# Seven block products in place of eight in the up-projection of a gated convolutional FFN

## What was changed

The first four tile pairs are computed as before. For each of the other 18, the 256 x 1024 weights (two outputs by two halves of the input channels) and the tokens (two halves of the input channels by two halves of the tokens) are taken as 2 x 2 blocks, and the four output blocks are made from seven block products in place of eight (Winograd's form of Strassen's scheme). A product is 4 blocks of 128 input channels, three matmuls each, on 274 columns. The sums of token blocks are made once, during the first four pairs. Of the four sums of weight blocks two (`S1`, `S3`) are made by transfers on GpSimd's queue, a load and then a load with `accum_op=ALU.add` onto it; two (`S2`, `S4`) by VectorE. The seven weight pieces of 128 x 512 are split in high and low parts one by one. VectorE adds the products to the outputs at seven places of a step, and later products accumulate onto earlier ones in PSUM. The norm factor of `b` is no longer multiplied into the SiLU but into the output of the down-projection; that of `a` stays. The first tap moves to ScalarE for these 18 pairs. The splits of all 22 hidden tiles come at the end of the up-projection, since their buffers are in use until then. Many semaphores get a second use and a new name, and buffers are placed anew; both are left out here.

```diff
+        def load_piece(m, j):
+            f = FS + m
+            if j == A11:
+                src = up_piece(f, 0, 0)
+            elif j == A12:
+                src = up_piece(f, 0, 1)
+            else:
+                src = up_piece(f, 1, 1)
+            sp.dma_start(piece(pieceR, m, j)[:, :, :], src).then_inc(arrived(m, j, 1)[0], 16)
+        def up_pieces():
+            for m in range(STEPS):
+                if m < 2:
+                    ready(sp, ("ub", FS - 3 + 2 * m))
+                for j in (A11, A12, A22):
+                    if m >= 2:
+                        sp.wait_ge(S["value_or_piece_used"], product_of(m - 2, j))
+                    load_piece(m, j)
...
+        def product(m, j):
+            ab, c = bank_of(m), bank_c(m)
+            lower, upper = slice(0, FHALF), slice(FHALF, FT)
+            if j == A11:
+                out, first, x_hi, x_lo = ab[:, 0, 0:FHALF], True, xnH[:, 0:KH, lower], xnL[:, 0:KH, lower]
+                if m >= 2:
+                    pe.wait_ge(*took(m - 2, "c11"))
+                else:
+                    pe.wait_ge(g_freed[(turn[("dn", 0)] + m) % 2], (turn[("dn", 0)] + m) // 2)
+            elif j == S2:
+                out, first, x_hi, x_lo = ab[:, 1, 0:FHALF], True, t2_high, t2_low
+                if m == 0:
+                    pe.wait_ge(S["tile_split"], tokens_at("split", KH - 1))
+                if m >= 2:
+                    pe.wait_ge(*took(m - 2, "c21"))
+            elif j == A12:
+                out, first, x_hi, x_lo = ab[:, 0, 0:FHALF], False, xnH[:, KH:KM, lower], xnL[:, KH:KM, lower]
+                pe.wait_ge(S["counted_or_copied"], TOOK + 2 * m + 1)
+            elif j == S3:
+                out, first, x_hi, x_lo = ab[:, 1, 0:FHALF], False, t3_high, t3_low
+                pe.wait_ge(*took(m, "u2"))
+            elif j == S1:
+                out, first, x_hi, x_lo = c, True, xnH[:, 0:KH, upper], xnL[:, 0:KH, upper]
+                if m == 0:
+                    pe.wait_ge(S["tile_split"], tokens_at("split", KH))
+                    pe.wait_ge(S["y_nat"], KM)
+                if m >= 2:
+                    pe.wait_ge(*took(m - 2, "c12"))
+            elif j == A22:
+                out, first, x_hi, x_lo = ab[:, 1, 0:FHALF], False, t4_high, t4_low
+                pe.wait_ge(*took(m, "u3"))
+            else:
+                out, first, x_hi, x_lo = c, False, xnH[:, KH:KM, upper], xnL[:, KH:KM, upper]
+                pe.wait_ge(*took(m, "c22"))
+            pe.wait_ge(S["score_or_low"], product_of(m, j))
+            w_hi, w_lo = pieceH[j], piece(pieceL, m, j)
+            for k in range(KH):
+                pe.matmul(out, w_hi[:, k, :], x_hi[:, k, :], start=first and k == 0, stop=False, skip_group_check=True)
+                pe.matmul(out, w_hi[:, k, :], x_lo[:, k, :], start=False, stop=False, skip_group_check=True)
+                last = pe.matmul(out, w_lo[:, k, :], x_hi[:, k, :], start=False, stop=k == KH - 1, skip_group_check=True)
+            last.then_inc(S["value_or_piece_used"], 1)
+        for m in range(STEPS):
+            for j in range(7):
+                product(m, j)
...
+        pe.wait_ge(*took(STEPS - 2, "c21"))
+        out = begin(("dn", 0))
+        for f in range(NF):
+            k, block = f % HALF_F, NF + f // HALF_F
+            if k == 0:
+                pe.wait_ge(S["w_split"], split_turn(block))
+            pe.wait_ge(S["hw_split"], f + 1)
+            for i, (a, b) in enumerate(ffn_halves()):
+                last = three_passes(out[:, i, 0:b - a], fview(whi, block)[:, k, :], fview(wlo, block)[:, k, :], hfH[f][:, a:b], hfL[f][:, a:b],
+                                    f == 0, f == NF - 1)
+            if k == HALF_F - 1:
+                last.then_inc(g_ready if f == NF - 1 else S["dn_half"], 1)
+        state_rows(0)
+        for n in range(1, KM - 1):
...
-            step(dve.tensor_tensor(acv[f % 2][:, :], acv[f % 2][:, :], rt560[:, :], ALU.mult))
...
+        def token_sums(p):
+            dve.wait_ge(S["tile_high"], tokens_at("plain", p))
+            top_x, low_x = ytmp[2 * (p % 2)], ytmp[2 * (p % 2) + 1]
+            t1, t2, t3, t4 = [x[:, p, :] for x in (t1_plain, t2_plain, t3_plain, t4_plain)]
+            step(dve.tensor_tensor(t1, top_x[:, 0:FHALF], top_x[:, FHALF:], ALU.subtract))
+            step(dve.scalar_tensor_tensor(t2, low_x[:, FHALF:], -1.0, t1, ALU.mult, ALU.subtract))
+            step(dve.tensor_tensor(t3, low_x[:, FHALF:], top_x[:, FHALF:], ALU.subtract), free=True)
+            step(dve.scalar_tensor_tensor(t4, t2, -1.0, low_x[:, 0:FHALF], ALU.mult, ALU.subtract), S["tile_split"], free=True)
+        def token_lows(p):
+            dve.wait_ge(S["tile_high"], tokens_at("high", p))
+            for low, plain, high in ((t3_low, t3_plain, t3_high), (t2_low, t2_plain, t2_high), (t4_low, t4_plain, t4_high)):
+                last = dve.tensor_tensor(low[:, p, :], plain[:, p, :], high[:, p, :].bitcast(F32), ALU.subtract)
+            step(last, S["tile_split"], free=True)
+        def first_low():
+            dve.wait_ge(S["tile_high"], tokens_at("high", KH))
+            step(dve.tensor_tensor(xnL[:, 0:KH, FHALF:], t1_plain[:, :, :], xnH[:, 0:KH, FHALF:].bitcast(F32), ALU.subtract), S["tile_split"], free=True)
+        def second_sum(m):
+            dve.wait_ge(*arrived(m, S1, 2))
+            dve.wait_ge(*arrived(m, A11, 2))
+            step(dve.tensor_tensor(piece(pieceR, m, S2)[:, :, :], piece(pieceR, m, S1)[:, :, :], piece(pieceR, m, A11)[:, :, :], ALU.add), S["count_or_sum"], free=True)
+        def fourth_sum(m):
+            dve.wait_ge(S["count_or_sum"], SUMS + 2 * m + 1)
+            step(dve.tensor_tensor(piece(pieceR, m, S4)[:, :, :], piece(pieceR, m, S2)[:, :, :], piece(pieceR, m, A12)[:, :, :], ALU.add), S["count_or_sum"], free=True)
+        def low_piece(m, j):
+            dve.wait_ge(S["relu_or_high"], product_of(m, j))
+            step(dve.tensor_tensor(piece(pieceL, m, j)[:, :, :], piece(pieceR, m, j)[:, :, :], pieceH[j][:, :, :].bitcast(F32), ALU.subtract), S["score_or_low"], free=True)
+        def take_u2(m):
+            dve.wait_ge(S["value_or_piece_used"], product_of(m, S2))
+            dve.wait_ge(S["counted_or_copied"], TOOK + 2 * m + 1)
+            step(dve.tensor_tensor(u2[:, :], bank_of(m)[:, 1, 0:FHALF], p1_copy[m % 2][:, :], ALU.add), S["compare_or_take"], free=True)
+        def take_c11(m):
+            f = FS + m
+            dve.wait_ge(S["value_or_piece_used"], product_of(m, A12))
+            dve.wait_ge(S["ua_in"], 3 * (f - 1))
+            x, src = aext[f % 2], bank_of(m)
+            ext = x[:, AEXT:].rearrange("p (b e) -> p b e", b=DEC_BATCH)
+            dve.tensor_tensor(ext[:, :, FEXT:], src[:, 0, 0:NS].rearrange("p (b e) -> p b e", b=DEC_BATCH),
+                              rt560[:, 0:NS].rearrange("p (b e) -> p b e", b=DEC_BATCH), ALU.mult)
+            step(dve.tensor_tensor(x[:, 0:FHALF - NS], src[:, 0, NS:FHALF], rt560[:, NS:FHALF], ALU.mult), S["compare_or_take"], free=True)
+        def take_u3(m):
+            dve.wait_ge(S["value_or_piece_used"], product_of(m, S3))
+            step(dve.tensor_tensor(u3[:, :], bank_of(m)[:, 1, 0:FHALF], p1_copy[m % 2][:, :], ALU.add), S["compare_or_take"], free=True)
+        def take_c22(m):
+            dve.wait_ge(S["value_or_piece_used"], product_of(m, S1))
+            dve.wait_ge(*took(m, "u3"))
+            if m:
+                dve.wait_ge(S["hot_or_hidden"], DEC_BATCH + m)
+            step(dve.tensor_tensor(bval[:, FHALF:], bank_c(m), u3[:, :], ALU.add), S["compare_or_take"], free=True)
+        def take_c21(m):
+            dve.wait_ge(S["value_or_piece_used"], product_of(m, A22))
+            step(dve.tensor_tensor(bval[:, 0:FHALF], bank_of(m)[:, 1, 0:FHALF], p1_copy[m % 2][:, :], ALU.add), S["compare_or_take"], free=True)
+        def take_c12(m):
+            dve.wait_ge(S["value_or_piece_used"], product_of(m, S4))
+            dve.wait_ge(*took(m, "u2"))
+            step(dve.tensor_tensor(c12[:, :], bank_c(m), u2[:, :], ALU.add), S["compare_or_take"])
+            step(dve.tensor_tensor(aext[(FS + m) % 2][:, FHALF - NS:AEXT], c12[:, :], rt560[:, FHALF:], ALU.mult), S["compare_or_take"], free=True)
+        def taps(m):
+            x, w = aext[(FS + m) % 2], ffn_col[:, FS + m, :]
+            dve.wait_ge(S["counted_or_copied"], TOOK + 2 * m + 2)
+            step(dve.scalar_tensor_tensor(yext[:, :], x[:, 1:1 + OUT_W], w[:, 1:2], yext[:, :], ALU.mult, ALU.add))
+            step(dve.scalar_tensor_tensor(yext[:, :], x[:, 2:2 + OUT_W], w[:, 2:3], yext[:, :], ALU.mult, ALU.add), S["ua_conv"], free=True)
+        def gate_pieces(m):
+            dve.wait_ge(S["ua_silu"], FS + m + 1)
+            dve.wait_ge(*took(m, "c22"))
+            dve.wait_ge(*took(m, "c21"))
+            step(dve.scalar_tensor_tensor(hf[FS + m][:, :], bval[:, :], -1.0, acv[0][:, :], ALU.mult, ALU.mult), S["hot_or_hidden"], free=True)
...
+        for m in range(STEPS):
```

(200 more changed lines are left out.)

229 lines of the change are left out of this document (168 added, 61 removed).

## What the kernel has to compute

```python
xn2 = rms_norm(x, g_ffn)                 # 548 tokens here x 1024
up = xn2 @ w_up                          # w_up: 1024 x (2 * 2816)
a_up, b_up = up[..., :D_FF], up[..., D_FF:]
a_ext = jnp.concatenate([ffn_past, a_up], axis=1)
a_c = causal_dwconv(a_ext, fcw, fcb)     # three taps for each channel
x = x + (jax.nn.silu(a_c) * b_up) @ w_down
return x, ..., a_ext[:, -(FFN_CONV_W - 1):]
```

## Baseline

| what | value |
| --- | --- |
| median of 3 executions | 1184.63 us (1181.61 to 1184.64) |
| span of the profiled execution | 1218.6 us |
| TensorE busy, share of the span | 1112.9 us, 91% |
| VectorE busy | 773.0 us, 63% |
| ScalarE busy | 311.0 us, 26% |
| GpSimd busy | 176.6 us, 14% |
| the three matmul lines of the FFN and of the output projection (L1307, L1308, L1309), share of the chain that ended last | 12% each |
| bytes moved by DMA | 134.49 MB, 110 GB/s on average |

### Profiler output for the unedited kernel

One profiled execution on the slowest core, in us unless ns is written; L12 is line 12 of the kernel. 1 busy time (PEld: TensorE's weight loads), 2 busy tenths in 40 slices (PEclk: granted clock), 3 DMA queues, 4 the chain that ended last, 5 costly groups with the idle time before them and its releaser, 6 DMA issues.

```text
span 1218.6 us, 16828 instructions
## 1 busy us (share of the span) xinstructions
PE 1112.9 (91%) x6738; PEld 896.5 (74%) x6738; DVE 773.0 (63%) x1576; ACT 311.0 (26%) x634; POOL 176.6 (14%) x187
## 2 busy tenths in 40 slices
PE   5999999998889999966677799999999999999996
PEld 3658897763667743435345479999999999999996
DVE  5297997788879899888451154486666665552211
ACT  2111233122101234422122232432323222232220
POOL 0012110000011223156653400000000000001011
PEclk9999999999889999976667899999999999999999
DMA  9110640105044445256747433123232323133331
GB/s 309 46 69 6 216 149 1 69 1 176 32 171 129 150 163 173 81 160 209 224 143 234 121 80 104 35 70 99 76 98 76 98 77 98 55 88 98 90 106 35
DMA packets 109607, 134.49 MB, mean 110 GB/s; under 512 B 8081, under 2 KB 76588, under 8 KB 108484
## 3 DMA queue, kind: packets, MB, share of 16 engines
q1 hardware_dynamic: 90997, 76.67, 20.8%
q0 software_dynamic: 13184, 45.42, 12.0%
q10 hardware_dynamic: 5349, 11.34, 2.7%
HBM read 127.89 MB, written 5.51 MB: 109 GB/s over the span
## 4 chain that ended last, share of the span: by engine, by line
PE 75%; DVE 13%; issue 5%; ACT 4%; another core or an unknown queue 2%; DMA 1%; ACTq 0%; DVEq 0%
PE G L1307 12%; PE G L1308 12%; PE G L1309 12%; PE G L1017 8%; PE G L782 6%; PE G L802 6%; PE TB L1145 2%; ACT late L2291 2%; PE G L954 2%; DVE junk L1626 2%; PE UB L1242 2%; DVE ksel L1842 1%; PE UB L1133 1%; PE G L1112 1%
## 5 line engine op out<-in xcount | busy, mean ns | idle before, releaser
L1307 PE MATMUL G<-xnH,whi 128*128 128x274 f32 x704 | 205.2, 291 | 1.1 <-DVE aext L1998 0.7
L1308 PE MATMUL G<-xnL,whi 128*128 128x274 f32 x704 | 203.5, 289 | 0.0
L1309 PE MATMUL G<-xnH,wlo 128*128 128x274 f32 x704 | 202.9, 288 | 0.0
L1017 PE MATMUL G<-xnT,wring 128*128 128x280 f32 x512 | 142.3, 433 | 9.2 <-ACT sgb L2087 3.7
L1307 PEld LDWEIGHTS G<-xnH,whi 128*128 128x128 f32 x704 | 132.4, 188 | 1.8 <-issue 0.9
L1308 PEld LDWEIGHTS G<-xnL,whi 128*128 128x128 f32 x704 | 133.4, 189 | 0.0
L1309 PEld LDWEIGHTS G<-xnH,wlo 128*128 128x128 f32 x704 | 133.1, 189 | 0.0
L1017 PEld LDWEIGHTS G<-xnT,wring 128*128 128x128 f32 x512 | 101.1, 204 | 40.8 <-issue 7.8
L1929 DVE TENSOR_TENSOR wlo<-wraw,whi 128x2048 fp32r<-128x2048 f32 (+1 forms) x38 | 76.4, 2011 | 86.2 <-ACT whi L2462 85.5
L2602 POOL DMA_INDIRECT ksel<-in_cache_k_dram,gather_row x64 | 69.1, 1080 | 336.9 <-DVE gather_row L1794 176.0
L1307 PE MATMUL G<-hfH,whi 128*128 128x274 f32 x352 | 102.6, 292 | 0.0
(11 more groups left out here) (423 smaller groups left out, 2111.6 us busy)
## 6 DMA issues: line engine op xcount, KB each, us to landing
wraw<-in_w_up_dram SPq DMA_DIRECT2D x44, 512.0 KB, 5.1
wring<-in_w_in_dram SPq DMA_DIRECT2D x8, 2048.0 KB
wraw<-in_w_down_dram SPq DMA_DIRECT2D x16, 704.0 KB, 4.5
qB<-scr_q SPq DMA_DIRECT2D x32, 256.0 KB
wring<-in_w_in_dram ACTq DMA_DIRECT2D x3, 2048.0 KB
wring<-in_w_o_dram SPq DMA_DIRECT2D x2, 2048.0 KB
toep<-scr_toep SPq DMA_DIRECT2D x1, 2432.0 KB, 15.1
wqi<-in_w_in_dram SPq DMA_DIRECT2D x2, 1024.0 KB, 9.6
```

What stands on the lines that cost most here:

```text
L1017: last = pe.matmul(out[:, i, 0:b - a], w[:, j, c:c + P], x[:, j, a:b], start=(j == 0), stop=(j == depth - 1))
L1307: pe.matmul(out, w_hi, x_hi, start=start, stop=False)
L1308: pe.matmul(out, w_hi, x_lo, start=False, stop=False)
L1309: return pe.matmul(out, w_lo, x_hi, start=False, stop=stop)
```

## On the chip

New time over old: 1.0161, so slower.

The kernel became slower: 1200.68 us (1197.14 to 1204.56, 4 runs) against 1184.64 us (1181.61 to 1186.62, 4 runs) before, a ratio of 1.0161 with a 95% interval of 1.0134 to 1.0187. The loss is 16.0 us.

A forecast was written before the change was run, and what follows sets the result against it. VectorE as much as TensorE was to set an up-projection step of about 11.2 us; 18 times 0.9, or 16 us, gained, less 3 us for late splits and the end, gave 1171 us, range 1159 to 1193 us.

The forecast's parts named there:

- TensorE alone set the time before: Up-projection before the change: TensorE busy all 50.00 us, 396 matmuls of 126.3 ns, a step of 96 lasting 12.12 us.
- the 84 matmuls left in a step: Each of 18 changed up-projection steps: 84 matmuls at 126.3 ns, 10.61 us; 27 us gained if TensorE stayed the limit.
- VectorE would share the pace: Changed up-projection steps: VectorE's work priced at 10.2 to 12.2 us, step about 11.2 us, 16 us gained in all.
- the strongest way to the other side: GpSimd's queue: two chains a step of load, wait, adding load; if serial, some 15 us a step, kernel near 1235 us.
- the likeliest case: Changed up-projection steps: about 11.2 us, set by VectorE as much as TensorE, short TensorE waits for takes; 16 us gained.
- The row that was read as a load of 192 KB: GpSimd's queue: a 192 KB load taken to land after 2.7 us, with adding supposed to cost double.
- The 3 us taken off: Ahead of the down-projection and at the end: 22 late hidden splits and seven late scalings reduce the gain by 3 us.

## Review

### Why the prediction missed

The prediction was 1171 us, with a range of 1159 to 1193 us, and a gain; the kernel took 1200.68 us and lost 16.0 us. The main cause of the loss is the way in which GpSimd makes two of the weight sums: it issues a load, waits until it has landed, issues an adding load, and does the same for the second sum, one after the other on one queue. Each such chain takes 6.59 us in the trace, two take 13.2 us, and a step lasts 12.94 us on average where it lasted 12.12 before. With the two loads issued ahead of the two adds, and nothing else changed (below: the kernel with the paired loads), the kernel took 1165.29 us, 0.9868 (0.9843 to 0.9892) of the kernel before. With the waits kept and the adding loads made plain ones, which leaves the additions out, it took 1163.30 us. So the cause is the two together: a landing waited for in series that has an add ahead of it in its queue. A load directly behind an add lands 5.5 us after its issue (median), and one with no add directly ahead of it 3.5 us, in the kernel with the paired loads.

- That TensorE alone set the time before, and that the 84 matmuls left in a step would take 10.61 us, was right in kind: in the kernel with the paired loads a step takes 10.71 us, and TensorE has no wait from 826 to 990 us.
- That VectorE would share the pace and make a step of 11.2 us was mis-sized. VectorE's work was priced between 10.2 us (operations that overlap) and 12.2 us (operations that wait for each other), with the step in the middle. Added up again from the prediction's own figures (1.05 ns for each of some 8,200 elements, and 0.06 or 0.19 us for each of 20 operations) the bounds are 9.8 and 12.4 us, and the middle hardly moves. The low price holds: in the kernel with the paired loads VectorE is busy for 48.47 of 50 us, which is 10.4 us of a step of 10.71 us, and TensorE does not wait for it there. Its timeline (start, duration, line, operation) has the operations of 512 elements 0.60 to 0.61 us apart, though each is recorded with 0.68 or 0.69 us:

```profile
900.14 0.68 DVE L2254 TENSOR_TENSOR pieceL<-piece,pieceH 128x512 fp32r<-128x512 f32 x1
900.74 0.44 DVE L2295 TENSOR_TENSOR c<-TB,u 128x274 f32<-128x274 f32 x1
901.21 0.45 DVE L2296 TENSOR_TENSOR aext<-c,rt 128x274 f32<-128x274 f32 x1
901.57 0.68 DVE L2244 TENSOR_TENSOR piece<-piece,piece 128x512 f32<-128x512 f32 x1
902.17 0.69 DVE L2254 TENSOR_TENSOR pieceL<-piece,pieceH 128x512 fp32r<-128x512 f32 x1
902.78 0.69 DVE L2249 TENSOR_TENSOR piece<-piece,piece 128x512 f32<-128x512 f32 x1
```

  The exception is line 2296, which waits for line 2295 ahead of it and starts 0.47 us after it, where 0.44 us is recorded. The Trainium skill, on the page Perfetto Trace Analysis under Optimizing Scalar/DVE Operations, says that half of the overhead in an instruction's profiled duration overlaps with the next instruction. These rows agree: in each operation of 512 elements that the next one follows, 0.08 us of the recorded 0.68 or 0.69 us lies under the next.
- That the transfers would be the strongest way to the other side was right; their size was not. Some 15 us a step and 1235 us, a loss of 50 us, were named, and 12.94 us and a loss of 16.0 us were measured. The sum doesn't add up either: a landing of 2.7 us and an add of twice that, in two chains, are 16.2 us. And the add's price came in another way than was thought: GpSimd doesn't wait for the add to land, it issues the next load 0.77 us behind it, and that load lands late.
- The step that failed is the one that made a step of the likeliest case last about 11.2 us, set by VectorE and TensorE, with the transfers left out of it: it lasted 12.94 us, set by them. Their chains should have stood in the sum from the start, as an issue and a landing, twice a step, against 10.6 us for TensorE. The row that was read as a load of 192 KB is a store out of SBUF with no other transfer directly ahead of it, and landed after 2.7 us; a load of 256 KB behind an add lands after 5.5 us. With 2.7 us in place of 5.5 a chain of 6.59 us would be 3.8 us (an estimate from these numbers), and two would fit; as they are they don't.
- The Trainium skill, on the page DMA: Bandwidth & Descriptors under Anatomy of one DMA, gives a fixed 2.0 us and the bytes divided by 436 GB/s for a transfer on GpSimd's path, which for 256 KB is 2.6 us (an estimate from that page). The traces show 3.5 us for such a load without an add directly ahead of it and 5.5 us behind one: they differ from that estimate, and the measurement decides. The same page, under SWDGE vs HWDGE vs iDMA, gives plain transfers to SyncE or ScalarE and adding ones to GpSimd. With the first loads moved to SyncE's queue the kernel took 1166.69 us, but with all of them kept on GpSimd's queue in the paired order it took 1165.29 us, so no run here shows that the choice of queue matters once the wait is out of the way.
- The 3 us taken off for the late splits of the hidden tiles and for the end were too few. In the kernel with the paired loads, the waits of TensorE from the up-projection to the end (who waited for whom; us in total, times, longest) are these and two more, of 1.1 and 0.8 us, that have like ones of 0.6 and 0.7 us in the kernel before:

```profile
PE G L1531 <- DVE pieceL L2254: 4.0, 1, 4.0
PE G L1531 <- DVE u L2276: 1.6, 1, 1.6
PE G L1440 <- DVE wlo L2123: 1.4, 1, 1.4
PE G L1531 <- DVE u L2260: 1.3, 1, 1.3
PE TB L1531 <- DVE bval L2284: 1.1, 1, 1.1
```

  The first two products cost 4.0 and 1.3 us, which the prediction put at nothing: the low parts of the first weight pieces, and a take behind them, are only then ready. The last step and the first down-projection cost 1.6, 1.1 and 1.4 us, behind the splits of the hidden tiles and of the weights. Together that is 9.4 us. Of the 18 x (12.12 - 10.71) = 25.4 us that the products save, 17.1 us are left in the up-projection of that kernel (756.4 to 1010.6 us, 254.2 us against 271.3), and 17.5 us in the medians (1182.78 - 1165.29). In the change as it was made, the transfers take 34.0 us (288.2 - 254.2) from these 17.1, and the balance is the loss.

### What to carry to other kernels

Price a transfer that the program waits for as a period: issue, what stands ahead of it in its queue, and landing, times the number of such waits in a step, and set that against the step of the engine that should be the limit; a mean bandwidth (140 GB/s in a window of the change, 170 with the paired loads) shows nothing of it. When the period is too long, issue independent loads ahead of the first wait: here the same transfers in another order turned a loss of 16.0 us into a gain of 17.5 us. When an operation is taken from the limiting engine, look for the unit that will be last in the shortened step, also among the queues.

### What the runs showed of the hardware

An adding transfer takes more of the DMA engines' time than a plain one. From 840 to 970 us the software queue (packets, MB, share of 16 engines) reads so in the change, and then in the kernel whose second transfers are plain loads in place of adding ones:

```profile
q0 software_dynamic: 11927, 10.16, 45.3%
```

```profile
q0 software_dynamic: 3850, 12.63, 33.0%
```

With half of the transfers adding, a packet has 852 bytes on average and the queue takes 4.5% of the engines' time for a MB; with all of them plain, 3,281 bytes and 2.6%. The kernel with the paired loads, again half adds, moves 12.75 MB in 57.6%, the same 4.5% for a MB.

A wait of TensorE can be followed by a stretch at the lower clock. After the wait of 2.38 us that ended at 907.94 us in the trace of the change, the granted clock fell (columns as in the windows above, the clock ahead of the last two):

```profile
905.00:908.00 3.00, 0.62 (x6) 0.41 (x4) 2.96 (x6) 1.15 (x2) 0.84 (x2) 1.00 0.70 215
909.00:912.00 3.00, 3.00 (x15) 3.00 (x14) 2.98 (x7) 1.26 (x3) 0.21 (x1) 0.50 1.00 167
912.00:915.00 3.00, 3.00 (x25) 3.00 (x24) 2.16 (x5) 1.58 (x3) 1.88 (x2) 0.98 0.03 11
```

From 909 to 912 us it stood at 0.50, that is 1.2 GHz of 2.4, and 15 matmuls were issued where the next 3 us had 25. Of the 15 waits for the take of `u` between 820 and 1040 us two were followed by such a stretch, this one and one of 1.73 us, and the longest, of 3.1 us, was not. What decides it is open.
